# First weight unit behind three norms: product on the residual times the scale, root and shift applied behind it

### What does this kernel compute?

```python
def rms_norm(x, g):
    y = x * lax.rsqrt(jnp.mean(x * x, axis=-1, keepdims=True) + RMS_EPS)
    return y * g

for l in range(2):
    sh1, sc1, g1, sh2, sc2, g2 = jnp.split(c_act @ ada_w[l] + ada_b[l], 6, axis=-1)
    h = rms_norm(x, norm1_g[l]) * (1.0 + sc1) + sh1
    x = x + g1 * token_mixer(h, ...)      # h @ w_in comes first in it
    h = rms_norm(x, norm2_g[l]) * (1.0 + sc2) + sh2
    x = x + g2 * conv_ffn(h, ...)         # h @ w_up comes first in it
return rms_norm(x, final_g)
```

### Which lines change?

Behind three of the norms (the second of layer 1, the first and second of layer 2) the first weight unit (for the first norm, both halves of the queries) no longer multiplies `h`, but `xT` times the scale `am`, split into high and low by `plain_high` and `plain_low` into room that the hidden layer uses. Sum of squares and spread stand inside that unit. `shift_sums` on VectorE forms the sum of weight rows times shift before GpSimd overwrites the raw weights, and a small product of TensorE sums it over the partitions. Root and shift are applied to the unit's result in PSUM, or on its way out of PSUM. The later units still multiply `h`. The products of `keep_clock` behind these norms are gone.

```diff
--- before
+++ after
...
+        wsum, wcol, spread_sb = ft[:, 1, :], ft[:, 1, 2 * P:2 * P + 2], fy[:, 1, :]
+
+        def plain(n, c8):
+            if n == 2:
+                return hid_lo[:, 1 + c8, :], hid_hi[:, c8, :] if c8 < KD - 1 else hid_lo[:, KD + 1, :]
+            return hid_hi[:, c8, :], hid_lo[:, c8, :]
...
-                    pool.wait_ge(s_ss, 2 * l)
+                    pool.wait_ge(s_ws, 3)
...
+                    if q == 2:
+                        pool.wait_ge(s_ws, 3 * l + 1)
...
+                    pool.wait_ge(s_ws, 2)
                     low(l + 1, 0)
...
+                    if c8 == 3 and not chunks or c8 == (2 if u == 2 else 4) and chunks:
                         high(l, u)
...
+            def plain_high(n, c8):
+
+                act.wait_ge(s_xu, KD * n + c8 + 1)
+                s.activation(plain(n, c8)[0], xT[:, c8, :], ACT.Copy,
+                             scale=am[:, n % 2, c8:c8 + 1]).then_inc(s_ph, 1)
...
+                    high(l, 1)
                     norm_root(2 * l)
-                norm_high(2 * KD * l, 0, l, 1)
+                norm_high(2 * KD * l, 0, l, l + 1)
+                if l:
+                    act.wait_ge(s_wc, 2)
+                    s.activation(spread_sb, bank[6], ACT.Copy).then_inc(s_sp, 1)
...
-                for u in (16, 17, 18):
-                    high(l, u)
+                n = 2 * l + 1
+                high(l, 16)
+                high(l, 17)
+                if l == 0:
+                    act.wait_ge(s_mod, 3)
+                for c8 in range(KD // 2):
+                    plain_high(n, c8)
+                high(l, 18)
+                if l == 0:
+                    act.wait_ge(s_mod, 4)
+                plain_high(n, KD // 2)
+                plain_high(n, KD // 2 + 1)
                 sqrt_table()
-                last_squares(KD + 2 * KD * l, 2 * l + 1, AOUT // 2 if l == 0 else None)
-                norm_root(2 * l + 1)
-                norm_high(2 * KD * l + KD, 24, l, 19)
+                last_squares(KD + 2 * KD * l, n, AOUT // 2 if l == 0 else None)
+                plain_high(n, KD - 2)
+                plain_high(n, KD - 1)
+                norm_root(n)
+                high(l, 19)
+                norm_high(2 * KD * l + KD, 24, l, U_UP + 2)
+                s.activation(spread_sb, bank[7], ACT.Copy).then_inc(s_sp, 1)
...
+                    if f == 0:
+                        act.wait_ge(s_scl, l + 1)
+                        s.activation(a_ps, a_ps, ACT.Identity, bias=wcol[:, 0:1])
+                        act.drain()
...
+                    act.wait_ge(s_mod, 6)
+                    for c8 in range(KD - 2):
+                        plain_high(2, c8)
                     high(l + 1, 0)
...
+                if l + 1 < L:
+                    plain_high(2, KD - 2)
+                    plain_high(2, KD - 1)
...
+            def plain_low(n, chunks):
+
+                for c8 in chunks:
+                    hi, lo = plain(n, c8)
+                    dve.wait_ge(s_ph, KD * (n - 1) + c8 + 1)
+                    v.scalar_tensor_tensor(out=lo, in0=xT[:, c8, :], scalar=am[:, n % 2, c8:c8 + 1],
+                                           in1=hi.bitcast(F32), op0=ALU.mult, op1=ALU.subtract).then_inc(s_pl, 1)
+
+            def shift_sums(l, u, shift, width, chunks, acc):
+
+                r = slot_of(l, u)
+                dve.wait_ge(s_w[r], 32 * ((l * UNITS + u) // RAW + 1))
+                for i, k in enumerate(chunks):
+                    src, scalar = w_raw[:, r, i * width:(i + 1) * width], mod[:, shift + k:shift + k + 1]
+                    if k == 0:
+                        v.tensor_scalar(acc, src, scalar, None, ALU.mult)
+                    else:
+                        v.scalar_tensor_tensor(out=wsum[:, 0:width] if k == KD - 1 else acc, in0=src, scalar=scalar,
+                                               in1=acc, op0=ALU.mult, op1=ALU.add)
+                    last = dve.drain()
+                last.then_inc(s_ws, 1)
...
+                    if q == 3 and n < 2 * L:
+                        plain_low(n, range(KD - 2))
...
+                        if c8 == KD - 1 and n == 2:
+                            shift_sums(1, 1, 0, T, range(KD // 2, KD), bank[6])
...
+                if n < 2 * L:
+                    plain_low(n, (KD - 2, KD - 1))
...
+                for t in range(TT) if l else ():
+                    projected(dve, l, 0, t)
+                    if t == 0:
+                        dve.wait_ge(s_sp, 2)
+                    heads = tok[:, 0:NH, t, :].rearrange("p h (s d) -> p s h d", s=2)
+                    for copy in range(2):
+                        last = v.scalar_tensor_tensor(out=heads[:, copy], in0=bank[t].rearrange("p (h d) -> p h d", h=NH),
+                                                      scalar=ms[:, t:t + 1],
+                                                      in1=spread_sb.rearrange("p (h d) -> p h d", h=NH),
+                                                      op0=ALU.mult, op1=ALU.add)
+                    last.then_inc(s_qev, 1)
...
+                    if q == 2:
+                        if l == 0:
+                            modulation(AOUT // 2 - 1, 24, 36)
+                        shift_sums(l, U_UP, 24, 2 * P, range(KD), bank[7][:, 0:2 * P])
+                    if q == 3 and l == 0:
+                        modulation(AOUT // 2, 36, 40)
+
+                x_update(l, 16, before_out)
                 norm(l, 2 * l + 1, 2 * KD * l + KD, 1)
...
+                    if f == 0:
+                        dve.wait_ge(s_wc, 2 * l + 1)
+                        v.tensor_copy(wcol, bank[6][:, 0:2])
+                        dve.wait_ge(s_sp, 2 * l + 1)
+                        unit_used(dve, l, U_UP)
+                        v.tensor_tensor(a_ps, a_ps, spread_sb, ALU.mult)
+                        dve.drain().then_inc(s_scl, 1)
+                        v.tensor_tensor(v_ps, v_ps, spread_sb, ALU.mult)
...
+                    if f == 0:
+                        v.scalar_tensor_tensor(out=ft[:, 0, :], in0=v_ps, scalar=wcol[:, 1:2], in1=y,
+                                               op0=ALU.add, op1=ALU.mult).then_inc(s_fv, 1)
+                    else:
+                        v.tensor_tensor(ft[:, f % 2, :], v_ps, y, ALU.mult).then_inc(s_fv, 1)
...
+                    if q == 3:
+                        turned(AUNITS)
+                        dve.drain()
+                        shift_sums(1, 0, 0, T, range(KD // 2), bank[6])
...
+                    elif u < 2:
+                        pe.wait_ge(s_ph, KD + k + 1)
+                        src_hi, src_lo = plain(2, k)
...
-                else:
-                    pe.wait_ge(s_xu, KD * n + 6)
-                    keep_clock(4, spare)
-                    sum_squares(n, (2,))
-                    keep_clock(3, spare)
-                    spread(n)
-                    keep_clock(6, spare)
...
+                        if l and (u, kk) == (0, 0):
+                            sum_squares(2, (2,))
+                        if l and (u, kk) == (0, 2):
+                            spread(2)
+                        if l and (u, kk) == (1, 0):
+                            pe.wait_ge(s_ws, 3)
+                            m(bank[6], ones[:], wsum, start=True, stop=True).then_inc(s_wc, 1)
...
                         if f == 0:
+                            pe.wait_ge(s_pl, KD * (2 * l) + kk + 1)
+                            src_hi, src_lo = plain(2 * l + 1, kk)
+                        else:
+                            src_hi, src_lo = h_of(kk)
+                        if f == 1:
                             pe.wait_ge(s_hhi, l * 2 * KD + KD + kk + 1)
...
+                        if f == 0 and kk == 1:
+                            sum_squares(2 * l + 1, (2,))
+                        if f == 0 and kk == 4:
+                            spread(2 * l + 1)
+                    if f == 0:
+                        for e in range(2):
+                            shifted = m(bank[6][:, e:e + 1], wsum[:, e * P:(e + 1) * P], ones[:, 0:1],
+                                        start=True, stop=True)
+                        shifted.then_inc(s_wc, 1)
```

More of the change, by code:

```diff
@@ L328, in build @@
         s_ms = sem("s_ms")
+        s_ph, s_pl, s_ws, s_wc, s_sp, s_scl = (sem(n) for n in ("s_ph", "s_pl", "s_ws", "s_wc", "s_sp", "s_scl"))
         block = ctx.enter_context(nc.Block())
@@ L794, in norm_high @@
             def norm_high(chunks, shift, l, u):
-                if chunks:
-                    high(l, u)
                 for c8 in range(KD):
@@ L800, in norm_high @@
                         early_scaled(3)
-                    if c8 == 3 and not chunks:
+                    if c8 == 3 and not chunks or c8 == (2 if u == 2 else 4) and chunks:
                         high(l, u)
@@ L883, in _ @@
                                 .then_inc(s_mvev, 1)
-                    if u == 1:
+                    if u == 1 and l == 0:
                         for t in range(2):
```

(98 more changed lines are left out.)

### What did one profiled run look like?

How to read it: one execution, slowest core, us unless ns; L and a number is a source line. 1 busy time by engine, 2 the same in 40 slices (tenths; PEclk the granted TensorE clock), 3 DMA queues, 4 the chain that set the end, 5 groups by cost and what they waited for, 6 DMA issues and landing times.

```text
span 1430.1 us, 17504 instructions
## 1 busy us (share of the span) xinstructions
PE 1399.9 (98%) x7022; PEld 1155.3 (81%) x7022; DVE 634.3 (44%) x1078; ACT 517.9 (36%) x690; POOL 658.5 (46%) x306
## 2 busy tenths in 40 slices
PE   5999999999999999999999999999999999999998
PEld 5888878887788888888878888787878888888886
DVE  5855377575644455443141546674342112111231
ACT  5413453561433333321142235355343333333112
POOL 3543235327445555455523523524445545545562
PEclk8999999999999999999999999999999999999999
DMA  9832220134466666664432312000123233223231
GB/s 363 278 106 89 66 82 1 60 104 133 119 192 192 197 183 183 189 202 140 140 107 73 118 60 89 30 1 1 60 79 98 88 94 113 88 89 107 82 106 59
DMA packets 181989, 163.18 MB, mean 114 GB/s; under 512 B 16053, under 2 KB 147605, under 8 KB 181909
## 3 DMA queue, kind: packets, MB, share of 16 engines
q1 hardware_dynamic: 180720, 161.83, 35.5%
q10 hardware_dynamic: 1189, 0.25, 0.1%
HBM read 159.96 MB, written 2.10 MB: 113 GB/s over the span
## 4 chain that ended last, share of the span: by engine, by line
PE 77%; issue 10%; POOL 5%; ACT 3%; POOLq 3%; DMA 1%; DVE 1%; ACTq 0%; SPq 0%; DVEq 0%
PE psum L1712 19%; PE psum L1714 19%; PE psum L1713 19%; PE psum L1747 4%; PE psum L1748 4%; PE psum L1750 3%; POOL w_lo L579 2%; POOLq L660 1%; PE psum L1756 1%; PE psum L1865 1%; POOLq L661 1%; POOL sqb L664 1%; PE psum L1692 1%; POOL mixt L658 1%; POOL qm L641 1%
## 5 line engine op out<-in xcount | busy, mean ns | idle before, releaser
L579 POOL TENSOR_TENSOR w_lo<-w_raw,w_hi 128x2048 fp32r<-128x2048 f32 x75 | 346.6, 4621 | 412.5 <-ACT w_hi L770 411.1
L770 ACT ACTIVATE w_hi<-w_raw 128x2048 fp32r<-128x2048 f32 (+2 forms) x103 | 191.0, 1854 | 560.9 <-PE psum L1714 460.4
L1712 PE MATMUL psum<-h_hi,w_hi 128*128 128x512 f32 x928 | 367.3, 396 | 1.4 <-POOL w_lo L579 1.4
L1714 PE MATMUL psum<-h_hi,w_lo 128*128 128x512 f32 x928 | 361.5, 390 | 0.0
L1713 PE MATMUL psum<-h_lo,w_hi 128*128 128x512 f32 x928 | 361.3, 389 | 0.0
L1712 PEld LDWEIGHTS psum<-h_hi,w_hi 128*128 128x128 f32 x928 | 174.5, 188 | 36.6 <-POOL w_lo L579 2.2
L1714 PEld LDWEIGHTS psum<-h_hi,w_lo 128*128 128x128 f32 x928 | 174.2, 188 | 36.8
L1713 PEld LDWEIGHTS psum<-h_lo,w_hi 128*128 128x128 f32 x928 | 174.5, 188 | 34.1
L584 POOL TENSOR_TENSOR w_lo<-w_raw,w_hi 128x1792 fp32r<-128x1792 f32 (+2 forms) x28 | 112.4, 4013 | 134.6 <-ACT w_hi L770 134.6
L1605 DVE SCALAR_TENSOR_TENSOR fy<-psum,par,fy 128x511 f32<-128x511 f32 x44 | 33.0, 750 | 269.3 <-ACT fy L996 269.3
L1712 PE MATMUL psum<-hid_hi,w_hi 128*128 128x512 f32 x352 | 137.8, 392 | 0.0
(11 more groups left out here) (292 smaller groups left out, 1899.1 us busy)
## 6 DMA issues: line engine op xcount, KB each, us to landing
w_raw<-in_ffn_up SPq DMA_DIRECT2D x88, 512.0 KB, 4.9
a_raw<-in_ada_w SPq DMA_DIRECT2D x56, 512.0 KB, 4.5
w_raw<-in_w_in SPq DMA_DIRECT2D x48, 512.0 KB, 4.3
w_raw<-in_ffn_down SPq DMA_DIRECT2D x32, 512.0 KB, 4.4
w_raw<-in_w_out SPq DMA_DIRECT2D x16, 512.0 KB, 4.4
a_raw<-in_ada_w SPq DMA_DIRECT2D x7, 1024.0 KB, 6.1
w_raw<-in_ffn_down SPq DMA_DIRECT2D x16, 384.0 KB, 3.0
a_mqk<-in_ada_w SPq DMA_DIRECT2D x4, 1024.0 KB, 9.0
```

Source lines behind the costliest of these rows:

```text
L579: g.tensor_tensor(w_lo[:, slot_of(l, u), :], w_raw[:, slot_of(l, u), :], w_hi[:, u % HI, :].bitcast(F32), ALU.subtract).then_inc(s_lo, 1)
L770: s.activation(w_hi[:, u % HI, 0:n], w_raw[:, r, 0:n], ACT.Copy).then_inc(s_hi, 1)
L1712: m(ps, l_hi, r_hi, start=first, stop=False)
L1714: return m(ps, l_lo, r_hi, start=False, stop=last)
```

### How fast was the old version?

| what | value |
|---|---|
| time, median of 3 runs | 1430.82 us (1430.75 to 1431.95) |
| the profiled execution's own time | 1431.81 us |
| span of the profile | 1430.1 us, 17504 instructions |
| busy share TensorE, its weight load, VectorE, ScalarE, GpSimd | 98%, 81%, 44%, 36%, 46% |
| granted clock of TensorE, mean | 0.994 |
| `w_hi` of one unit, 128x2048, ScalarE (L770) | 1854 ns mean, 103 in all |
| `w_lo` of one unit, 128x2048, GpSimd (L579) | 4621 ns mean, 75 in all |
| one product of 128x128 by 128x512 (L1714) | 390 ns mean, overlapping the next |
| chain that ended last | PE 77%, issue 10%, POOL 5%, ACT 3% of the span |

### What was predicted before the run?

TensorE was taken to bound the kernel except in holes behind three norms: 18.0 us vanish, 8.3 return, 1.2 more gained, about 11 us, less 1 to 2, giving 1421 us (8 in 10 between 1417 and 1425.5).

### What happened to the run time?

Change in run time: +0.32%.

The changed kernel takes 1435.03 us (median of 8 runs, 1434.20 to 1438.35) against 1431.28 us for the kernel before (8 runs): ratio 1.0032, 95% interval 1.0023 to 1.0041. The forecast was 1421 us.

A forecast was written before the change was run, and what follows sets the result against it.

The forecast's parts named there:

- are split while the last product still runs: First unit behind each norm: six of eight chunks updated by then, last two needed some 8 us later; 18.0 us vanish.
- some 11 us forecast: Gain around the three norms: 18.0 us of holes, minus 8.3 us coming back, plus 1.2 us, about 11 us.
- The holes of 6 us behind the norms: TensorE's sums, spreads and fillers behind three norms, 5.98, 5.98 and 6.00 us; all 18.0 us were to vanish.
- the sum of squares and the spread came back: Inside the first units, sum of squares (1.05 us) and spread (1.16 us) return, 3 x 2.2 us of the 8.3.
- The deduction of 1 to 2 us: Taken off about 11 us for scaling the first unit's result and for VectorE's sums of weights in layer 1.
- the chain that scales the first unit's result: About 7 us on ScalarE and VectorE ahead of the fourth up unit's split, whose slack is some 4.5 us.
- VectorE's sums of weights in layer 1: About 4 us, delaying the first unit's low part to about the moment it is needed.
- The path to a slower kernel that was named: TensorE without fillers idles, clock halves for one unit behind each norm: 3 x 10.9 us more, near 1453 us; slower 0.04.

### Why was the prediction wrong?

- **The main cause.** Six new instructions of VectorE behind each second norm, which form the remainders of the early chunks from two operands in SBUF, ran into GpSimd's squares and its remainder of the next weight unit. They took 9.97 us in layer 1 and 11.60 us in layer 2 instead of about 4.1 us. That made the kernel 3.8 us slower (1435.03 against 1431.28 us) instead of some 10 us faster. The update of the seventh chunk of the residual stands behind them, and TensorE's sum of its squares stands inside the last unit ahead of the norm; so TensorE waited 6.19 and 2.73 us there, and then ran for about 6 and 3 us at a granted clock of 0.50. With one operand of the six read from PSUM, and nothing else changed, the kernel took 1421.45 us instead of 1435.03; with GpSimd's work in that stretch taken away instead, 1420.78 us.
- **The rule behind it.** In the traces before and after, VectorE's instructions of 128x512 that read one operand from PSUM keep their 0.74 to 0.76 us beside GpSimd. Those with two operands in SBUF wait until GpSimd's instruction is done, or make it wait: in the changed kernel eight of the twelve remainders started beside an instruction of GpSimd, and each ended 0.54 to 0.56 us behind its end, whether it lasted 1.04 or 4.76 us. The Trainium skill, in "SBUF — State Buffer", section "Who interferes with whom", states that "A DVE instruction with two SBUF inputs contends with a GpSimd instruction that reads SBUF", and in section "SBUF: two separate sides" that whichever of the two starts first has the shared pair of ports for the whole instruction. The trace agrees: a remainder that started 0.24 us after the start of GpSimd's 4.71 us took 5.03 us, and in the other direction GpSimd's sum took 1.54 us instead of 1.29.
- **The step that failed.** The prediction took the chunks that "are split while the last product still runs" as free, because the residual is updated in time for it. It looked at when the inputs are ready, and gave the six instructions on VectorE no time of their own. It looked neither at where they stand in VectorE's order, ahead of the update that the last product's unit waits for, nor at the GpSimd work that runs beside them. They took 9.97 and 11.60 us. Freed of the collision the six cost 4.0 to 4.1 us, which fits into the 4.48 us for which VectorE idled there in layer 2 before the change.
- **The rest of the sum held.** With one operand in PSUM, the three stretches around the norms were 2.5, 2.4 and 4.0 us shorter than in the kernel before, 8.9 us together, against some 11 us forecast ahead of a deduction of 1 to 2 us. The holes of 6 us behind the norms vanished, and the sum of squares and the spread came back at about 1 us each. Its 1421.45 us is the forecast time of 1421 us; but some 0.9 of its 9.8 us lie outside these stretches, and no run shows why.
- **The deduction of 1 to 2 us was only half right.** It took off for two things: the chain that scales the first unit's result, ahead of the fourth up unit's split, and VectorE's sums of weights in layer 1, ahead of the first unit's low part. The chain did delay that split, by 2.5 us in layer 1 of the changed kernel, but TensorE did not wait for it. Layer 1 did lose about 1 us through VectorE, but at the updates of the last chunks and not at the low part: with one operand in PSUM, TensorE still waited 0.47 us there for the squares of the first six chunks and 0.52 us for those of the seventh, and not at all in layer 2. The sums of weights (4.4 us of VectorE's time) are not the whole of it. With GpSimd's work taken away they stood in the same queue, and a wait of 0.21 us was left; there an addition of 128x4 that the change moved to where GpSimd works took 0.18 us instead of 1.24, and GpSimd's squares were short. What the sums of weights cost alone, no run shows.
- **The path to a slower kernel that was named** was that TensorE would idle without its fillers and lose its clock. The clock did fall behind both waits, but with fillers (products that nobody reads) put into those waits the kernel took 1430.79 us, so the clock cost 4.2 of the 13.6 us that the collision cost. The waits came first; and they lay ahead of the norm, where the prediction had looked for them behind it.
- **Behind the first norm of layer 2** the change brought 2.5 us as it stood: there its six remainders met almost none of GpSimd's work and took 4.07 us. That was luck of timing: they began 3.7 us ahead of GpSimd's next instruction. With the fillers, and with GpSimd's work behind the second norms taken away, they began 3.0 and 3.2 us ahead of it and took 8.41 and 8.42 us. It cost nothing even so: the stretch took 79.5 us in both, against 79.3 us in the changed kernel and 81.9 us before, because the update behind them came early enough for TensorE. The four diagonals met GpSimd's work and took 4.98 us instead of 0.88, but TensorE waited only 0.17 us for them, against 0.27 us before.

### What carries over to other kernels?

Before an instruction is moved to VectorE, look at where its operands lie: its price may be read from a row of the same shape only if as many of them lie in SBUF, and if GpSimd does as much beside it. Where both must run at once, read one operand from PSUM, or place the work where GpSimd is idle. The two runs that did so left out part of the computation (one read an old product in place of the residual, the other cut GpSimd's squares short and copied raw weights in place of their remainder), so no run shows a complete kernel of 1421 us. And whatever is put ahead of an in-order engine's next update is on the path of all that waits for that update, even if its own result is wanted much later.

### What did the runs show that I had not expected?

- A remainder that meets GpSimd does not run on at a share of its speed; all eight that met it ended 0.54 to 0.56 us behind GpSimd's instruction, whatever the length of that one. In layer 2, with GpSimd busy for 9.81 of 11.70 us, the six instructions stretched from 4.1 to 11.60 us.
- A small `TENSOR_SCALAR` with one tensor operand, SBUF to SBUF (the diagonals, 128x128), was caught as well: four took 4.98 us beside GpSimd's 4.60 us, the first of them 4.39 us. All four traces with the change show it; no run took GpSimd's work away from them.
- Behind a wait of 2.73 us TensorE still formed its sum of squares at a clock of 0.96, and only then fell to 0.50, for some 3 us. Behind the wait of 6.19 us it came back at 0.50, for some 6 us.
